# Folding the norm weight into the split of turned tiles

### Which function is being tuned?

```python
def rmsnorm(x, g):
    xf = x.astype(jnp.float32)
    y = xf * lax.rsqrt(jnp.mean(xf * xf, axis=-1, keepdims=True) + EPS)
    return (y * g.astype(jnp.float32)).astype(x.dtype)
...
    for l in range(DEPTH):
        y = swiglu_2(rmsnorm(h, ffn1_pre_g[l]), ffn1_w_gu[l], ffn1_w_down[l])
        h = h + 0.5 * rmsnorm(y, ffn1_post_g[l])
        u = rmsnorm(h, mix_pre_g[l])
        proj = u @ w_in[l]
...
        y = swiglu_2(rmsnorm(h, ffn2_pre_g[l]), ffn2_w_gu[l], ffn2_w_down[l])
        h = h + 0.5 * rmsnorm(y, ffn2_post_g[l])
```

### What was edited?

The SBUF copy goes. ScalarE reads the PSUM bank and applies the norm weight as its per-partition scale, in four instructions of 128 columns, since each 128-column block of a bank has its own weight column. VectorE reads PSUM as well, and multiplies and subtracts in one instruction, again four per bank. ScalarE now waits for the transposes alone.

```diff
-            def hi_tile(tt, gained=False):
+            def hi_gained_tile(tt, which):
                 for g in range(2):
                     n["g"] += 1
-                    if gained:
-                        n["gained"] += 1
-                        act.wait_ge(s_gained, n["gained"])
-                        src = pT[:, g, :, :].rearrange("p k s -> p (k s)")
...
+                    act.wait_ge(s_tps, n["g"])
+                    for kk in range(4):
+                        k = 4 * g + kk
+                        ins = nc.scalar.activation(uT_hi[:, k, tt * P:(tt + 1) * P],
+                                                   tp[:, (n["g"] - 1) % 2, kk * P:(kk + 1) * P], ACT.Copy,
+                                                   scale=pre_g[:, which * KD + k:which * KD + k + 1])
+                    ins.then_inc(s_thi, 1)
...
-            def gained_tile(which):
-                for g in range(2):
-                    n["g"] += 1
-                    dve.wait_ge(s_tps, n["g"])
-                    cs = slice(which * KD + 4 * g, which * KD + 4 * g + 4)
-                    nc.vector.tensor_tensor(pT[:, g, :, :].rearrange("p k s -> p (k s)").rearrange("p (k s) -> p k s", k=4),
-                                            tp[:, (n["g"] - 1) % 2, :].rearrange("p (k s) -> p k s", k=4),
-                                            pre_g[:, cs].unsqueeze(2).to_broadcast([P, 4, P]), ALU.mult) \
-                      .then_inc(s_gained, 1)
-            def lo_tile(tt, gained=False):
+            def lo_gained_tile(tt, which):
                 for g in range(2):
                     n["thi"] += 1
+                    n["g"] += 1
+                    dve.wait_ge(s_thi, n["thi"])
+                    for kk in range(4):
+                        k, ts = 4 * g + kk, slice(tt * P, (tt + 1) * P)
+                        ins = nc.vector.scalar_tensor_tensor(out=uT_lo[:, k, ts],
+                                                             in0=tp[:, (n["g"] - 1) % 2, kk * P:(kk + 1) * P],
+                                                             scalar=pre_g[:, which * KD + k:which * KD + k + 1],
+                                                             in1=uT_hi[:, k, ts].bitcast(F32), op0=ALU.mult,
+                                                             op1=ALU.subtract)
+                    ins.then_inc(s_tlo, 1)
...
-                gained_tile(which)
-                lo_tile(0, True)
+                lo_gained_tile(0, which)
```

More of the change, by code:

```diff
@@ L333, in program @@
         s_tps = sem("s_tps")
-        s_gained = sem("s_gained")
         s_thi = sem("s_thi")
@@ L1550, in hi_chunk_a, with hi_tile @@
                 n["a"] += 1
-            def hi_tile(tt, gained=False):
+            def hi_gained_tile(tt, which):
                 for g in range(2):
                     n["g"] += 1
-                    if gained:
-                        n["gained"] += 1
-                        act.wait_ge(s_gained, n["gained"])
-                        src = pT[:, g, :, :].rearrange("p k s -> p (k s)")
-                    else:
-                        act.wait_ge(s_tps, n["g"])
-                        src = tp[:, (n["g"] - 1) % 2, :]
+                    act.wait_ge(s_tps, n["g"])
[5 more added lines that the diff above has]
+                    ins.then_inc(s_thi, 1)
+            def hi_tile(tt):
+                for g in range(2):
+                    n["g"] += 1
+                    act.wait_ge(s_tps, n["g"])
+                    src = tp[:, (n["g"] - 1) % 2, :]
                     nc.scalar.activation(uT_hi[:, 4 * g:4 * g + 4, tt * P:(tt + 1) * P],
@@ L2089, in _, with across @@
                             row_squares(other)
-                    hi_tile(tt, i + 1 == N_LAYERS)
+                    if i + 1 == N_LAYERS:
+                        hi_gained_tile(tt, 0)
+                    else:
+                        hi_tile(tt)
             for l in range(N_LAYERS):
-                def across(factor, chunk=False):
+                def across(factor, which, chunk=False):
                     n["acc"] += 1
                     out_squares(0, factor)
-                    hi_tile(0, True)
+                    hi_gained_tile(0, which)
                     out_squares(1, factor)
@@ L2101, in across @@
                         row_squares(1)
-                    hi_tile(1, True)
+                    hi_gained_tile(1, which)
                     if chunk:
@@ L2108, in _ @@
                 ffn(1, scaled=True)
-                across(0.5)
+                across(0.5, 3 * l + 1)
                 n["pre"] += 1
@@ L2114, in _ @@
                 front_chunk()
-                across(1.0, True)
+                across(1.0, 3 * l + 2, True)
                 ffn(1, l + 1 == N_LAYERS, scaled=True)
                 if l + 1 < N_LAYERS:
-                    across(0.5)
+                    across(0.5, 3 * (l + 1))
             n["acc"] += 1
@@ L2142, in lo_chunk_a, with lo_tile @@
                                         ALU.subtract).then_inc(s_alo, 1)
-            def gained_tile(which):
-                for g in range(2):
-                    n["g"] += 1
-                    dve.wait_ge(s_tps, n["g"])
-                    cs = slice(which * KD + 4 * g, which * KD + 4 * g + 4)
-                    nc.vector.tensor_tensor(pT[:, g, :, :].rearrange("p k s -> p (k s)").rearrange("p (k s) -> p k s", k=4),
-                                            tp[:, (n["g"] - 1) % 2, :].rearrange("p (k s) -> p k s", k=4),
-                                            pre_g[:, cs].unsqueeze(2).to_broadcast([P, 4, P]), ALU.mult) \
-                      .then_inc(s_gained, 1)
-            def lo_tile(tt, gained=False):
+            def lo_gained_tile(tt, which):
                 for g in range(2):
                     n["thi"] += 1
-                    if not gained:
-                        n["g"] += 1
+                    n["g"] += 1
+                    dve.wait_ge(s_thi, n["thi"])
[7 more added lines that the diff above has]
+                    ins.then_inc(s_tlo, 1)
+            def lo_tile(tt):
+                for g in range(2):
+                    n["thi"] += 1
+                    n["g"] += 1
                     dve.wait_ge(s_thi, n["thi"])
                     ks, ts = slice(4 * g, 4 * g + 4), slice(tt * P, (tt + 1) * P)
-                    src = pT[:, g, :, :].rearrange("p k s -> p (k s)") if gained else tp[:, (n["g"] - 1) % 2, :]
+                    src = tp[:, (n["g"] - 1) % 2, :]
                     nc.vector.tensor_tensor(uT_lo[:, ks, ts], src.rearrange("p (k s) -> p k s", k=4),
@@ L2433, in layer_norm @@
                 if gained:
-                    gained_tile(which)
-                lo_tile(0, gained)
+                    lo_gained_tile(0, which)
+                else:
+                    lo_tile(0)
                 if not routed:
@@ L2442, in layer_norm @@
                     signal(s_x)
-                    gained_tile(which)
-                lo_tile(1, gained)
+                    lo_gained_tile(1, which)
+                else:
+                    lo_tile(1)
             def post_front(tt, slot):
@@ L2478, in across @@
                 signal(s_vecused)
-                gained_tile(which)
-                lo_tile(1, True)
+                lo_gained_tile(1, which)
             def attend(kind, dst, ahead, item, done=None, opening=None, early=None):
```

### Where does the old version spend its time?

One profiled execution on the slowest core, in us unless ns is written; L12 is line 12 of the kernel. 1 busy time (PEld: TensorE's weight loads), 2 busy tenths in 40 slices (PEclk: granted clock), 3 DMA queues, 4 the chain that ended last, 5 costly groups with the idle time before them and its releaser, 6 DMA issues.

```text
span 2530.3 us, 32402 instructions
## 1 busy us (share of the span) xinstructions
PE 2481.9 (98%) x11877; PEld 2036.9 (81%) x11877; DVE 1770.7 (70%) x1750; ACT 1395.4 (55%) x1524; POOL 248.4 (10%) x317
## 2 busy tenths in 40 slices
PE   9999999999999999999999999999999999999998
PEld 7778877878888888887788888878888888887887
DVE  5755557789989989999755667785555556778554
ACT  5543444677777777777644555454444445554533
POOL 3000021000000000000141103010004210300000
PEclk9999999999999999999999999999999999999999
DMA  7354444699999999999785343355548644435551
GB/s 274 142 224 175 174 137 172 259 360 366 368 364 358 371 361 363 368 368 353 264 263 212 135 190 142 135 208 208 190 160 253 220 153 172 166 142 199 196 187 67
DMA packets 89577, 595.83 MB, mean 235 GB/s; under 512 B 11616, under 2 KB 11760, under 8 KB 22016
## 3 DMA queue, kind: packets, MB, share of 16 engines
q1 hardware_dynamic: 77760, 558.99, 58.2%
q0 software_dynamic: 11712, 35.43, 5.1%
HBM read 588.09 MB, written 6.29 MB: 235 GB/s over the span
## 4 chain that ended last, share of the span: by engine, by line
PE 80%; DVE 9%; ACT 4%; issue 3%; DMA 3%; POOL 1%; SPq 0%; DVEq 0%; ACTq 0%; POOLq 0%
PE pp L660 17%; PE pp L662 17%; PE pp L661 17%; PE acc L660 7%; PE acc L662 7%; PE acc L661 7%; DVE lo_a L2797 2%; PE tp L900 2%; DMA raw_a<-in_moe_gu 1%; ACT hi_a L1581 1%; DVE lo_a L2185 1%; PE tp L672 1%; PE acc L1040 1%; PE tp L1089 1%; DVE lo_b L2313 1%
## 5 line engine op out<-in xcount | busy, mean ns | idle before, releaser
L660 PE MATMUL pp<-hi_a,uT_hi 128*128 128x512 f32 (+1 forms) x2140 | 852.5, 398 | 10.1 <-DVE uT_lo L2660 2.7
L662 PE MATMUL pp<-hi_a,uT_lo 128*128 128x512 f32 (+1 forms) x2140 | 832.4, 389 | 0.0
L661 PE MATMUL pp<-lo_a,uT_hi 128*128 128x512 f32 (+1 forms) x2140 | 830.4, 388 | 0.0
L2276 DVE TENSOR_TENSOR lo_a<-raw_a,hi_a 128x2048 fp32r<-128x2048 f32 x282 | 649.7, 2304 | 125.6 <-ACT hi_a L1642 124.7
L1642 ACT ACTIVATE hi_a<-raw_a 128x2048 fp32r<-128x2048 f32 x282 | 537.9, 1909 | 23.7 <-DMA raw_a<-in_moe_gu 23.2
L660 PEld LDWEIGHTS pp<-hi_a,uT_hi 128*128 128x128 f32 x2140 | 402.1, 188 | 92.0 <-issue 9.9
L662 PEld LDWEIGHTS pp<-hi_a,uT_lo 128*128 128x128 f32 x2140 | 401.7, 188 | 85.7
L661 PEld LDWEIGHTS pp<-lo_a,uT_hi 128*128 128x128 f32 x2140 | 402.8, 188 | 76.4
L661 PE MATMUL acc<-lo_b,hT_hi 128*128 128x512 f32 x792 | 308.2, 389 | 0.0
L2313 DVE TENSOR_TENSOR lo_b<-raw_b,hi_b 128x2048 fp32r<-128x2048 f32 x115 | 263.4, 2290 | 44.9 <-ACT hi_b L1665 44.0
L660 PE MATMUL acc<-hi_b,hT_hi 128*128 128x512 f32 x572 | 223.8, 391 | 2.8 <-DVE lo_b L2313 2.8
(11 more groups left out here) (303 smaller groups left out, 2744.0 us busy)
## 6 DMA issues: line engine op xcount, KB each, us to landing
raw_a<-in_moe_gu SPq DMA_DIRECT2D x176, 1024.0 KB, 6.6
raw_a<-in_ffn_w_gu SPq DMA_DIRECT2D x88, 1024.0 KB, 6.7
raw_b<-in_moe_wd SPq DMA_DIRECT2D x87, 1024.0 KB, 8.5
raw_a<-in_w_in SPq DMA_DIRECT2D x70, 1024.0 KB, 6.8
raw_b<-in_ffn_w_down SPq DMA_DIRECT2D x44, 1024.0 KB, 4.9
raw_a<-in_ffn_gu SPq DMA_DIRECT2D x22, 1024.0 KB, 6.6
raw_a<-in_w_out SPq DMA_DIRECT2D x16, 1024.0 KB, 5.9
raw_a<-in_w_branch SPq DMA_DIRECT2D x12, 1024.0 KB, 6.0
```

Source lines behind the costliest of these rows:

```text
L660: nc.tensor.matmul(out_ap, l_hi, r_hi, start=start, stop=False, skip_group_check=True)
L661: nc.tensor.matmul(out_ap, l_hi, r_lo, start=False, stop=False, skip_group_check=True)
L662: return nc.tensor.matmul(out_ap, l_lo, r_hi, start=False, stop=stop, skip_group_check=True)
L2276: ins = nc.vector.tensor_tensor(lo_a[:, slot, cs], raw_a[:, slot, cs], hi_a[:, slot, cs].bitcast(F32), ALU.subtract)
```

### What were the times without the change?

| what | value |
|---|---|
| median time | 2538.57 us |
| span of the profiled execution | 2530.3 us |
| TensorE matmul busy | 2481.9 us (98%) |
| VectorE busy | 1770.7 us (70%) |
| ScalarE busy | 1395.4 us (55%) |
| the chain that ended last, by engine | TensorE 80%, VectorE 9%, ScalarE 4%, issue 3%, DMA 3% |
| banks multiplied by the norm weight | 24, from 1244.0 to 2342.5 us |

### What happened to the run time?

Change in run time: +0.2%.

The changed kernel takes 2541.32 us (median of 22 runs, 2532.34 to 2552.11) against 2536.51 us before (22 runs, 2530.68 to 2545.62). The ratio is 1.002, with a 95% interval of 1.0011 to 1.0029, so 2.8 to 7.4 us are lost. Single runs of one kernel differ by more than that, so where the loss lies is read from the traces.

What follows compares the result with a forecast made beforehand. TensorE, 98% busy, was taken as the bound, so only its gaps at six entries could move the time. Perhaps 1 us back against 3 to 9 us lost: net about +5 us, 2543 us, range 2534 to 2553 us.

Steps and rivals of the forecast that it cites:

- TensorE's wait for a read-out grows: After an entry, VectorE's delay of about 1.3 us per tile partly becomes TensorE gaps; one read-out already waits 0.49 us.
- High parts no sooner (1.2 to 1.6 us against 1.32 us), perhaps 1 us back: Per bank, four ScalarE instructions of 0.3 to 0.4 us; perhaps 1 us of TensorE's 4.9 us high-part waits returns.
- VectorE 1.2 to 1.5 us per bank and 1.3 us late per tile: VectorE's four subtracts per bank against 1.375 us before, none before the high part; tile finished at 4.1 us, not 2.75.
- Every one of six entries loses 0.5 to 1.5 us: VectorE's lateness at splits and read-outs becomes TensorE gaps at each of six entries, 3 to 9 us in all.
- The way to the faster side: Overlap makes a bank's high part under 0.9 us, later low parts hide under products: 2534 us; chance 0.13 faster by over 0.2%.

### Why was the prediction right, and where its terms were off?

The forecast was slower by about 5 us, 2543 us in a range of 2534 to 2553 us; measured are 2541.32 us, 4.8 us more than before. (An entry, below, is one of the six places in the second block where the normalised rows are turned and split, two tiles of two banks each; losses by part are read from the traces.) **The main cause is that VectorE comes later to the weight splits and read-outs that follow an entry.** That accounts for the 2.8 us lost at the five later entries and for part of the 3.2 us lost at the first. It used to multiply by the norm weight while ScalarE had nothing yet; now all of its work on a bank stands behind four ScalarE instructions, and TensorE waits longer for the bank that VectorE must read out next: 5.7 us in the second block against 1.5 us. With an idle VectorE instruction of 0.7 us per tile (1.2 us in two of them) put into the old kernel, and nothing else changed, the five later entries lost 2.5 us, where the change costs 2.8 us; with an idle ScalarE instruction of 0.6 us (1.0 us) behind the high parts they lost 0.1 us. With the changed kernel's low part in one instruction per bank (its weight left out), the loss of those entries fell from 2.8 us to 0.6 us.

- *TensorE's wait for a read-out grows.* Right: about 0.5 us became 1.3 us in the two entries ahead of the second feed-forward, with VectorE's weight split starting 1.16 us later behind the transposes.
- *High parts no sooner (1.2 to 1.6 us against 1.32 us), perhaps 1 us back.* The single instruction was sized rightly (0.38 us for an estimate of 0.3 to 0.4 us), its overlap was not: they start 0.25 us apart, and eight take 2.15 to 2.17 us, 1.08 us per bank. So 2.0 us came back from the waits for high parts, 4.9 to 2.9 us, where perhaps 1 us was forecast. The Trainium skill, ScalarE: Activation LUTs, section What ACT_TABLE_LOAD costs, gives 186 ns + 0.833 ns per column, 93 ns more for a per-partition operand, and 93 ns of overlap; by that, one of these is estimated at 386 ns. The trace agrees with its 380 ns, while an overlap of 0.13 us (0.38 us long, 0.25 us apart) is a little more than stated.
- *VectorE 1.2 to 1.5 us per bank and 1.3 us late per tile.* Mis-sized: 1.08 us per bank, so VectorE's work on a tile takes 0.4 us less than before (2.16 us against 2.58 us), and it is 0.65 us late where ScalarE was idle, 1.16 us where it had row squares to finish first. An engine can do less work and still hold up the others, because it starts later.
- *Every one of six entries loses 0.5 to 1.5 us.* Wrong in its spread: the net losses are 3.2 us, twice 1.1 us, 0.4 us and twice 0.1 us. Ahead of the mixer nothing waits for VectorE at once. Their sum, 6.0 us on the traces, lies within the forecast's 3 to 9 us less 1 us, but in part by luck: 1.6 us of half clock and 0.8 us of idle VectorE at the first entry, told next, were in no term of it.
- *Not foreseen: the first entry.* There VectorE's multiply had stood behind work of the layer norm, and TensorE had waited 2.06 us for the first high part. Without the multiply TensorE started the first tile 2.1 us sooner, but was only 0.2 us ahead at the second (16.85 us behind the same product of the experts' sum against 17.06 us), and then waited 2.27 us for the read-out where it had waited 0.49 us. Its granted clock was then 0.50 (1.2 GHz) for 3.4 us, which cost 1.6 us. With the old form in this entry alone, its 3.2 us of loss were gone from the trace. Of the longer wait, 0.6 us is VectorE's later split and 0.2 us TensorE's earlier arrival; for the 0.8 us in which VectorE sat idle with its inputs there, no cause is shown. Moving its code by 64 instructions did not change it (0.78 us), and what it waited for stays open.
- *The way to the faster side was a bank's high part in under 0.9 us.* It took 1.08 us. With both parts in one instruction of 512 columns per bank (the weight left out) it took 0.6 us and a low part 0.7 us, and the kernel ran at 0.9973 of the time before. In that kernel, which does less work, the new order wins 7.3 us on the trace; sliced into four, with the weight, it loses 6.0 us.

### What carries over to other kernels?

When two engines share a tile, ask what the second did while it waited for the first: work that filled a wait may cost nothing to keep, and what is moved behind the wait can make that engine late for everything next on its list. Count the instructions that a fused form needs as well as the passes it saves: four of 128 columns, with the weight, cost ScalarE 1.08 us where one of 512, without it, takes 0.6 us. And look for where an earlier start ends: here time won at the head of a stage was lost again where the slowest reader empties the next buffer, and a wait of about 2 us there also cost clock.

### What did the runs show of the hardware?

TensorE lost its full clock behind some waits of about 2 us and not behind others. In the first entry, waits of 2.27 us (the changed kernel), 2.22 us (the same with VectorE's code moved) and 1.97 us (the same with the low part in one instruction) were each followed by about 3.4 us at 0.50 (1.2 GHz); in the kernel before, a wait of 2.06 us there was not. Ahead of that entry's transposes, an idle time of 2.51 us in the old kernel with ScalarE held up was not followed by half clock, and one of 2.59 us in the old kernel with VectorE held up was. The length of the wait alone doesn't tell which.

No run here lets the low part follow the high part slice by slice within a bank: the Trainium skill, PSUM — Partial Sum Buffer, section PSUM bank collisions raise a hardware error, says that two engines must not access one bank in the same partitions at the same time, reads included.
